# Products that nobody reads, put in counted groups at two places of TensorE's program

## The edit

A helper issues a counted number of matmuls of 128x128 by 128x256, from constant weights, into a bank that holds nothing at that time. It waits for nothing. It is called in the opening (26 products between the 8 rows of the second `ada_w` block, then groups of 4, 2, 6 and 8) and once, with 14, between the pointwise projection and the output projection: 60 products in all.

```diff
+            def keep_busy(dst, count):
+
+                for _ in range(count):
+                    mm(dst[:, 0:256], wk_hi[:, 0, 0:P], wk_hi[:, 0, 0:256], start=True, stop=True)
+
...
                 row_part(KD + k, ps[5], k == 0, k == KD - 1)
                 if k % 2:
                     prefix_ka(1, k // 2, k // 2 + 1)
+                if k < KD - 1:
+                    keep_busy(ps[3], 2 if k % 2 else 5)
             early_turned(1)
             prefix_ka(1, 4, 5)
+            keep_busy(ps[3], 4)
             pe.wait_ge(sem["mod_sum"], 2)
...
             last.then_inc(sem["bias_done"], 1)
             prefix_ka(1, 5, 7)
+            keep_busy(ps[3], 2)
             pe.wait_ge(sem["bias_ready"], 1)
             mm(ps[5][:, 0:NKA], ones[:, :], bias, start=True, stop=True).then_inc(sem["bias_done"], 1)
             prefix_ka(1, 7, KD)
+            keep_busy(ps[3], 6)
 
             for n in range(NPRE):
                 own = PLAN[n]
                 if n == 0:
                     prefix_at(0)
+                    keep_busy(ps[3], 8)
                     project(own[0], whole, ready=[("h_lo", k + 1) for k in range(KD)])
...
+            keep_busy(ps[1], 14)
             for m in range(KD):
                 project(("out", m), front, ready=[("o_lo", k + 1) for k in range(4)] + [("p_lo", k + 1) for k in range(4)])
```

## What the kernel has to compute

```python
mod = silu(c) @ ada_w + ada_b
sh1, sc1, gt1, sh2, sc2, gt2 = jnp.split(mod, 6, axis=-1)
h = rms_norm(x, norm1_g) * (1 + sc1) + sh1
q, k, v, g_out, a_lr, u = jnp.split(h @ w_in, SPLITS, axis=-1)
log_a = log_sigmoid(a_lr @ w_alpha + b_alpha) / 16
o = rms_norm(gla_chunked(q, k, v, log_a), gla_norm_g) * silu(g_out)
u = causal_depthwise_conv(u_val * sigmoid(u_gate), conf_dw_w, conf_dw_b)
u = silu(group_norm(u)) @ conf_pw_w + conf_pw_b
x = x + gt1 * (concatenate([o, u]) @ w_out)
h = rms_norm(x, norm2_g) * (1 + sc2) + sh2
z_gate, z_val = jnp.split(causal_depthwise_conv(h @ w_up, ffn_dw_w, ffn_dw_b), 2, axis=-1)
x = x + gt2 * ((silu(z_gate) * z_val) @ w_down)
out = rms_norm(x, final_g)
```

## Baseline

| what | value |
|---|---|
| time of the profiled execution | 519.96 us |
| span of its slowest core (core 5); all cores | 518.1 us; 512.9 to 518.1 us |
| TensorE busy | 473.4 us, 91% of the span |
| VectorE, ScalarE, GpSimd busy | 73%, 50%, 31% |
| mean granted TensorE clock, core 5; all cores | 0.968; 0.968 to 0.982 |
| granted clock, 39 to 42 us, 42 to 51 us | 0.81, 0.50 |
| granted clock, 54 to 57 us, 57 to 60 us | 0.59, 0.84 |
| granted clock, 304 to 310 us | 0.50 |
| DMA share, 10 to 60 us | 0.99 to 1.01 |
| DMA share, 60 to 70 us | 0.43 |

### One profiled run, no edit

The page is one execution under the profiler, slowest core; times in us unless marked ns, Lnnn a source line. Parts: engine busy times, 40 slices in busy tenths (PEclk is TensorE's granted clock), DMA queues, the critical chain, the costliest instruction groups (busy, mean ns, idle before and its releaser), DMA issues.

```text
span 518.1 us, 9824 instructions; the slowest of 8 cores (512.9 to 518.1 us)
## 1 busy us (share of the span) xinstructions
PE 473.4 (91%) x3882; PEld 432.3 (83%) x3882; DVE 379.6 (73%) x637; ACT 261.5 (50%) x492; POOL 158.6 (31%) x117
## 2 busy tenths in 40 slices
PE   3478799999999999999988968999999999999993
PEld 0154699988998999988877968899999999999992
DVE  0162757799899998883675668876788888888864
ACT  2251785666767664642692384433334343434334
POOL 0001202111002322112343415434464646464503
PEclk9996899999999999989998979999999999999998
DMA  8999936678677877674248524489765565553002
GB/s 228 321 330 315 292 115 179 159 207 245 184 228 208 241 204 202 164 194 132 83 123 283 169 77 163 128 289 268 263 190 175 192 176 191 175 192 123 1 1 81
DMA packets 28060, 97.05 MB, mean 187 GB/s; under 512 B 3312, under 2 KB 4848, under 8 KB 27760
## 3 DMA queue, kind: packets, MB, share of 16 engines
q1 hardware_dynamic: 28016, 96.43, 61.9%
HBM read 95.37 MB, written 1.05 MB: 186 GB/s over the span
## 4 chain that ended last, share of the span: by engine, by line
PE 74%; DVE 9%; ACT 8%; DMA 6%; issue 2%; SPq 0%; DVEq 0%; ACTq 0%
PE ps L526 22%; PE ps L528 20%; PE ps L527 20%; DVE low L1274 4%; DMA raw<-in_xt 3%; PE ps L555 3%; DMA raw<-in_rows 3%; ACT w_hi L972 2%; PE ps L631 1%; PE ps L569 1%; DVE arena L1406 1%; PE ps L660 1%; ACT h_hi L1235 1%; ACT hx L1236 1%; PE ps L850 1%
## 5 line engine op out<-in xcount | busy, mean ns | idle before, releaser
L526 PE MATMUL ps<-h_hi,w_hi 128*128 128x258 f32 (+1 forms) x576 | 170.5, 296 | 7.5 <-DVE h_lo L1629 3.8
L1274 DVE TENSOR_TENSOR low<-raw,w_hi 128x1024 fp32r<-128x1024 f32 (+1 forms) x99 | 159.9, 1648 | 10.2 <-ACT w_hi L972 10.1
L528 PE MATMUL ps<-h_hi,low 128*128 128x258 f32 (+1 forms) x576 | 166.3, 289 | 0.0
L527 PE MATMUL ps<-h_lo,w_hi 128*128 128x258 f32 (+1 forms) x576 | 166.2, 289 | 0.0
L526 PEld LDWEIGHTS ps<-h_hi,w_hi 128*128 128x128 f32 x576 | 111.6, 194 | 14.4 <-issue 9.1
L528 PEld LDWEIGHTS ps<-h_hi,low 128*128 128x128 f32 x576 | 112.0, 195 | 0.0
L527 PEld LDWEIGHTS ps<-h_lo,w_hi 128*128 128x128 f32 x576 | 111.9, 194 | 0.1
L438 POOL TENSOR_TENSOR low<-raw,w_hi 128x1024 fp32r<-128x1024 f32 x27 | 70.0, 2592 | 122.4 <-ACT w_hi L972 111.4
L972 ACT ACTIVATE w_hi<-raw 128x1024 fp32r<-128x1024 f32 (+1 forms) x104 | 103.5, 1030 | 0.3
L526 PE MATMUL ps<-km_hi,w_hi 128*128 128x256 f32 x288 | 83.3, 289 | 1.9 <-DVE low L1274 1.4
L528 PE MATMUL ps<-km_hi,low 128*128 128x256 f32 x288 | 81.4, 283 | 0.0
(11 more groups left out here) (208 smaller groups left out, 616.6 us busy)
## 6 DMA issues: line engine op xcount, KB each, us to landing
raw<-in_rows SPq DMA_DIRECT2D x48, 512.0 KB, 8.3
raw<-in_wup SPq DMA_DIRECT2D x44, 512.0 KB, 3.7
raw<-in_win SPq DMA_DIRECT2D x24, 512.0 KB, 6.6
raw<-in_wdown SPq DMA_DIRECT2D x22, 512.0 KB, 3.7
raw<-in_xt SPq DMA_DIRECT2D x14, 512.0 KB, 10.2
raw<-in_xp SPq DMA_DIRECT2D x14, 512.0 KB, 3.7
raw<-in_wout SPq DMA_DIRECT2D x8, 512.0 KB, 6.6
resid<-in_xw SPq DMA_DIRECT2D x1, 1152.0 KB, 19.5
```

The lines of the kernel that those rows point to most:

```text
L526: mm(dst, wh, xh, start=start, stop=False)
L527: mm(dst, wh, xl, start=False, stop=False)
L528: return mm(dst, wl, xh, start=False, stop=stop)
L1274: V.tensor_tensor(low_of(SLABS[s])[:, 0:n], raw_of(SLABS[s])[:, 0:n], w_hi[SLOT[s]][:, 0:n].bitcast(F32), ALU.subtract).then_inc(sem["lo_d ...
```

## On the chip

The kernel now needs 0.86% less time.

The kernel with the products takes 514.97 us, the median of 5 runs (514.76 to 515.63), against 519.97 us before. The ratio is 0.9914, with a 95% interval of 0.9894 to 0.9933.

The account below looks back on a forecast made before the run. The prediction took the opening to be bound by the `ada_w` row transfers, then TensorE's chain, and the blocks behind by TensorE. Gains of 3.1 + 0.7 + 1.4 = 5.2 us gave 514.8 us, range 511.5 to 518.4 us.

Parts of the forecast that it names:

- The clock, the step on which the rest stood: Opening: TensorE's clock falls to 0.50 while it waits for rows; products filling the waits should hold it at 1.00.
- The 26 products: Between the `ada_w` rows: they take 3.1 us, about TensorE's idle time there, and should hide behind the transfers.
- The opening: From the last row through the first projection: 3.1 us gained up to the bias, 0.7 us in the first projection.
- The output projection: 14 products take 1.7 us inside 2.08 us of idle; of 1.7 us lost to the clock behind, 1.4 come back.
- The gain: Behind the opening: blocks bound by TensorE, transfers with slack from 60 us on, so 5.2 us should carry to the end.
- The way to the other side: Opening and output projection: clock falls anyway, products cost about 4 us, time 524 us; slower by over 0.5% 0.05.

## Afterwards

### Why the prediction was right

The main cause of the measured gain is that TensorE keeps its full clock through the opening, up to and through the first window projection. In the kernel before, the granted clock of 36 to 60 us was 0.72 to 0.93 on the eight cores; with the change it is 1.00 on all eight, and the stretch from the turn of the last `ada_w` rows to block 0's decay products went from 12.2 us in the mean (13.4 on the worst cores) to 10.0 us on every core. With the products of the opening alone the kernel took 514.21 and 515.62 us, a ratio of 0.9918 (0.9861 to 0.9976), against 0.9914 for the whole change. Of the 2.2 us that the mean core gains in this stretch, 0.9 are in the chain to the bias and 1.3 in the first projection behind it, which took 4.8 to 4.9 us on seven of eight cores before and 3.4 us on every core after.

- The clock, the step on which the rest stood: it falls where TensorE waits, between the rows for their transfers and ahead of the first projection for VectorE (1.28 us on core 5), and filling the waits holds it. The prediction named the first of the two. Shown: with the 26 products between the rows alone, the clock held through the chain behind the last row on all eight cores, and then fell at the first projection on six; with only the 20 behind the last row it fell on six of eight ahead of that chain, on five of them before 45 us and so ahead of the 20, but it was 1.00 through the first projection on all eight. So each group holds the clock in the stretch behind it. The view of waits of the kernel before, core 5, 33 to 47 us (us in total, times, longest), has the waits around the fall:

```profile
PE ps L555 <- DMA raw<-in_rows: 3.3, 5, 1.0
```

  The Trainium skill, "TensorE: Matmul & The Clock Gate", section "A second HAM failure mode: psum-queue depth-cycling", describes a kernel that cycles through PSUM banks, in which frequent short idles between groups of matmuls make the clock go up and down. The trace of this core agrees: no wait was longer than 1.0 us and the clock fell to 0.50. Such waits don't settle it on every core: core 6 waited 3.4 us, at most 1.2 us at a time, and kept 1.00 from 36 to 51 us.
- The 26 products were said to take 3.1 us and to hide behind the transfers. They hide: the last row landed at 44.38 us before and at 44.31 us after, on the slowest core of each. Their size was too small: by the spacing of starts on core 3 a group of five takes 0.78 us and one of two 0.32 us, 4.1 us in all.
- The opening was put at 3.8 us: 3.1 for the chain to the bias, 0.7 for the first projection. From the slowest core before to the slowest after, block 0's decay products start 3.6 us earlier (59.47 and 55.84 us), but the two parts were mis-sized against each other, by 0.9 and 0.8 us, and that the sum fits is luck. The bias is taken 2.2 us earlier (51.96 and 49.79 us), not 3.1, since not all of the chain halves with the clock: the 16 products of the bias go from 1.97 to 1.05 us, but the turn of the rows takes 0.65 us in the one and 0.54 us in the other, and the two products that end in the bias 0.47 us in both, for the clock was back at 1.00 there already. The other 1.5 us, not 0.7, come from the first projection. It was said to wait for VectorE's parts soon. It doesn't: it runs from 54.62 us on core 5 before without a wait, 3.3 us of it at half clock. Timeline of TensorE, first product of the projection and decay products, core 5 before and then core 3 after:

```profile
54.62 0.61 PE L526 MATMUL ps<-h_hi,w_hi 128*128 128x288 f32 x1 [1.28 <-DVE low L1274]
...
59.47 0.71 PE L631 MATMUL ps<-a_t,alpha 17*128 17x128 f32 x4
```

```profile
52.45 0.40 PE L526 MATMUL ps<-h_hi,w_hi 128*128 128x288 f32 x1 [0.34 <-DVE low L1286]
...
55.84 0.71 PE L631 MATMUL ps<-a_t,alpha 17*128 17x128 f32 x4
```

  Nor is 3.6 us what a typical core gains: the mean over the cores is 2.6 us, and core 3, which had kept its clock from 42 to 51 us before, gained 0.6 us. The prediction read one core, the slowest, which is among the three that had lost most.
- The output projection was put at 1.4 us. From slowest to slowest core the stage is 1.3 us shorter (33.7 and 32.4 us), in the mean of the cores 0.6 us, and between the kernels with and without the 14 products 0.4 to 0.8 us. This term was larger than what most cores gain: before, two cores kept 1.00 there without the 14 and took 32.7 and 32.4 us, and the six others 33.1 to 33.7 us. The half clock acted in part on steps that waited for VectorE anyway: on core 5 after, six steps that wait for it start every 0.67 us at full clock; before, four did, and the two behind them followed at half clock after 0.67 and 0.81 us. With the 14 alone three runs took 517.66 to 518.72 us, against 517.23 us for one run of before beside them, so no gain in the time was shown for it.
- A stage was not foreseen. From block 13's decay products to the last norm product, where no product was added, the mean core became 1.2 us faster (35.7 and 34.5 us). The granted clock of 226 to 236 us was below 1.00 on all eight cores before and on four of eight after. It doesn't enter the sum from slowest to slowest core, since core 3, the slowest after, fell there (36.2 us before on core 5, 36.4 after on core 3; core 3 itself took 35.1 us before, which is why its span didn't gain). Why fewer cores fall there was not tried.
- The gain was said to be carried through the blocks and to the end. From block 0 to block 13 the two kernels take 169.8 and 169.6 us, so nothing was given back there. Behind the output projection up to the last addition of the down projection they agree within 0.1 us on every core; after it, in the final norm and the store, 0.3 us of the mean is given back (218.68 and 219.00 us for the whole stretch), for a reason that no run here shows.
- So 514.8 us against 514.97 us came about from slowest to slowest core as 3.63 + 0.14 - 0.15 + 1.33 + 0.04 = 4.99 us, with 5.2 forecast. The mechanism was right; that it fits to 0.2 us is in part luck, with two errors in the opening that cancel and a stage that gained 1.2 us in the mean and nothing on the slowest core. The way to the other side, products that cost 4 us at half clock, needed the clock to fall in spite of them; its size was not worked out, as 34 products at 0.24 us are 8.2 us and nothing says that half of them would hide. The clock did fall with the products narrowed to 32 columns, on four of eight cores, and there the kernel took 519.0 us, no better than before: its slowest core decides.

### What to carry to other kernels

Before a fill is sized, look at the granted clock and the span of every core, not of the slowest alone: here identical programs lost between 0.07 and 0.28 of the clock over 24 us, and in the two profiled executions the slowest core gained 5.0 us and the mean core 4.2 us. Put the fill where the waits that drop the clock are, ahead of the stretch that pays for it, and where a transfer sets the pace, so that it costs nothing. Give each wait its own: fill between the rows held the chain behind them and not the first projection, fill behind the rows held the projection and not the chain, for which it came too late and which it lengthened by 1.3 us at half clock. A stage with its clock restored need not show in the time: ask what the steps at half clock were waiting for.

### What was not expected of the hardware

- The clock fell on a TensorE that the records show at work most of the time. On core 5 of the kernel before, five waits of together 3.3 us, the longest 1.0 us, came between rows, and it then did the work from 42 to 51 us at 0.50.
- The same program loses its clock by different amounts on each core: 36 to 60 us ran at 0.72 on three cores and at 0.93 on two. The Trainium skill, "TensorE: Matmul & The Clock Gate", section "What's actually happening", says that the activity monitor runs on by itself and doesn't start with the kernel, so that a change of clock comes at a different moment of the work each time. The spread over the cores agrees with it; no run here moved the work against the monitor on purpose.
- The clock can stay down under work: with the 60 products narrowed to 32 columns core 3 stood at 0.50 from 45 to 60 us while the records show TensorE busy 3.00 of 3 us in the windows from 45 to 48 and from 57 to 60 us.
- A product of 32 columns is hardly cheaper than one of 256 when each loads its weights: five took 0.66 and 0.78 us, between the same two rows.
- Over all kernels, 8 of 22 cores with the 46 opening products at 256 columns kept a clock of 1.00 from 226 to 236 us, 170 us later, and none of 32 others did (8 of these had the products at 32 columns). This is open.
